# Softmax denominators of the window attention: two half-width products become four quarter-width products, and ScalarE's logarithm and exponential change shape

**Profile.** One profiled execution on the slowest core, in us unless ns is written; L12 is line 12 of the kernel. 1 busy time (PEld: TensorE's weight loads), 2 busy tenths in 40 slices (PEclk: granted clock), 3 DMA queues, 4 the chain that ended last, 5 costly groups with the idle time before them and its releaser, 6 DMA issues.

```text
span 1343.4 us, 23562 instructions; the slowest of 8 cores (1339.1 to 1343.4 us)
## 1 busy us (share of the span) xinstructions
PE 1243.4 (93%) x8506; PEld 671.9 (50%) x8506; DVE 564.2 (42%) x954; ACT 557.6 (42%) x1143; POOL 100.4 (7%) x132
## 2 busy tenths in 40 slices
PE   3779999999999999999999999999999999988993
PEld 2446676453455346445534444456655555533441
DVE  3435442125613542461256445532244555553245
ACT  5544432406524550652353333421246474673221
POOL 0010011000100000010001111100000000000001
PEclk9689999999999999999999999999999999999997
DMA  7866785744754284456438888637644344463856
GB/s 202 163 126 120 159 136 79 116 64 91 157 79 64 77 157 64 79 134 87 67 76 190 185 177 188 143 54 129 88 61 78 52 78 61 64 118 88 153 155 224
DMA packets 117015, 153.98 MB, mean 115 GB/s; under 512 B 5544, under 2 KB 91112, under 8 KB 114680
## 3 DMA queue, kind: packets, MB, share of 16 engines
q0 software_dynamic: 90256, 90.74, 43.7%
q1 hardware_dynamic: 25208, 61.09, 15.5%
q10 hardware_dynamic: 1440, 0.65, 0.2%
HBM read 197.78 MB, written 29.10 MB: 169 GB/s over the span
## 4 chain that ended last, share of the span: by engine, by line
PE 84%; ACT 5%; issue 5%; DVE 3%; DMA 2%; ACTq 1%; DVEq 0%; POOL 0%; SPq 0%; POOLq 0%
PE ps L343 25%; PE ps L663 16%; PE ps L507 9%; PE ps L619 7%; ACT arena L753 4%; PE ps L425 4%; PE ps L402 4%; PE ps L698 2%; PE ps L356 2%; PE ps L437 2%; PE ps L628 2%; PE ps L344 2%; DVE arena L1075 1%; DVE arena L1078 1%; PE ps L373 1%
## 5 line engine op out<-in xcount | busy, mean ns | idle before, releaser
L1075 DVE TENSOR_TENSOR arena<-ps,arena 128x512 f32<-128x512 f32 (+8 forms) x344 | 193.0, 568 | 501.7 <-PE ps L508 151.2
L753 ACT ACTIVATE arena<-arena 128x512 bf16<-128x512 f32 (+9 forms) x363 | 264.7, 751 | 316.2 <-DVE arena L1075 236.9
L343 PE MATMUL ps<-sb_wbuf,arena 128*128 128x512 bf16 (+1 forms) x1710 | 389.7, 380 | 4.1 <-DVE arena L1075 4.1
L753 ACT ACTIVATE arena<-ps 128x512 bf16<-128x512 f32 (+8 forms) x343 | 175.9, 552 | 346.3 <-PE ps L344 117.3
L343 PEld LDWEIGHTS ps<-sb_wbuf,arena 128*128 128x128 bf16 (+1 forms) x1710 | 163.6, 98 | 203.1 <-issue 16.8
L663 PE MATMUL ps<-arena,sb_wbuf 128*128 128x384 bf16 (+1 forms) x1440 | 230.0, 313 | 0.0
L663 PEld LDWEIGHTS ps<-arena,sb_wbuf 128*128 128x128 bf16 x1440 | 138.4, 98 | 83.0 <-issue 12.0
L507 PE MATMUL ps<-arena,sb_wbuf 128*128 128x384 bf16 (+1 forms) x720 | 128.1, 330 | 0.0
L1075 DVE TENSOR_TENSOR arena<-ps,sb_gvec 128x512 bf16<-128x512 bf16 (+4 forms) x142 | 105.1, 776 | 54.5 <-PE ps L357 33.9
L1075 DVE TENSOR_TENSOR arena<-arena 128x1024 bf16<-128x1024 bf16 (+3 forms) x120 | 72.8, 613 | 64.5 <-ACT arena L753 60.1
L619 PE MATMUL ps<-sb_wbuf,arena 128*128 128x512 bf16 x432 | 99.7, 381 | 0.0
(11 more groups left out here) (112 smaller groups left out, 865.1 us busy)
## 6 DMA issues: line engine op xcount, KB each, us to landing
sb_wbuf<-w_in_a POOLq DMA_DIRECT2D x24, 1024.0 KB, 16.6
arena<-xw SPq DMA_DIRECT2D x16, 1024.0 KB, 8.7
sb_wbuf<-w_in_b POOLq DMA_DIRECT2D x16, 1024.0 KB, 14.7
sb_wbuf<-w_in_a POOLq DMA_DIRECT2D x24, 512.0 KB, 19.6
arena<-xw SPq DMA_DIRECT2D x36, 256.0 KB, 7.5
arena<-st_in SPq DMA_DIRECT2D x16, 512.0 KB, 13.5
ssamp<-arena SPq DMA_DIRECT2D x16, 512.0 KB, 2.8
sb_wbuf<-w_out_a POOLq DMA_DIRECT2D x8, 1024.0 KB, 16.5
```

Of the source, the lines that this page charges most:

```text
L343: e.matmul(psum[b][:T, 0:nco], lhsT=xTt[:, k, c0:c0 + T], rhs=wt[:, k, wc:wc + nco], start=k == 0, stop=False)
L753: return e.activation(out=out, in_=in_, func=func, **kw)
L1075: return e.tensor_tensor(out=out, in0=in0, in1=in1, op=op)
```

**Starting point.**

| | us |
|---|---|
| time, median of 3 (lowest to highest) | 1344.95 (1344.16 to 1346.1) |
| time of the profiled execution | 1344.98 |
| its span on the slowest core (cores: 1339.1 to 1343.4) | 1343.4 |
| TensorE busy in it | 1243.4 (93%) |
| VectorE busy | 564.2 (42%) |
| ScalarE busy | 557.6 (42%) |
| stretch 1069 to 1105 (head g = 1 from s = 4 on, 36 us): TensorE, ScalarE busy | 36.00, 22.87 |
| stretch 1142 to 1181 (39 us): TensorE, ScalarE busy | 37.57, 26.54 |
| stretch 1181 to 1226 (g = 3, most of it with `OB`, 45 us): TensorE, ScalarE busy | 35.90, 29.34 |

**Computes.**

```python
s = einsum(q, k) * HEAD_DIM**-0.5 - slopes * dist      # window of 128, causal
m = maximum(max(s), sink)
p = exp(s - m)
denom = sum(p) + exp(sink - m)                         # one learned sink per query head
o = einsum(p / denom, v)
h = h + (o * silu(z)) @ w_out                          # z, q = projections of rmsnorm(h)
```

**Patch.** The denominators of a full step (s < 8) are computed with 32 columns of ones instead of 64, as four products of 256 columns side by side, each into its own 32 rows of bank 7. Rows 32u to 32u+31 then hold the sums of half u // 2 and of the two heads q = u % 2 of it. The logarithm runs in place in PSUM with a sink table re-ordered to match (`esq`), as two instructions of 128 columns instead of four. The exponential reads PSUM and writes `rd` in the old layout, as eight instructions of 32 rows and 256 columns instead of one of 128 rows and 512. The step s = 8 keeps its products, and its logarithm too now runs in place. Bank 7 is freed by the exponential (`rd`) instead of the logarithm (`ld`).

```diff
@@ -145,7 +145,7 @@
         maskc = sbt("maskc", [128, 1184], BF16)
         wgu = sbt("wgu", [16, 1024], BF16)
         gvec = sbt("gvec", [128, 3, 16], F32)
-        sinkT = sbt("sinkT", [128, 16], F32); pmask = sbt("pmask", [128, 1], F32); es = sbt("es", [128, 16], F32); epm = sbt("epm", [128, 1], F32)
+        sinkT = sbt("sinkT", [128, 16], F32); pmask = sbt("pmask", [128, 1], F32); es = sbt("es", [128, 16], F32); esq = sbt("esq", [128, 8], F32); epm = sbt("epm", [128, 1], F32)
         ones = sbt("ones", [128, 2, 64], BF16)
         wglow_f = sbt("wglow_f", [128, 16, 16], F32); wglow = sbt("wglow", [128, 16, 16], BF16)
         rs0 = sbt("rs0", [128, 8], F32); rs1 = sbt("rs1", [128, 10], F32)
@@ -693,10 +693,14 @@
                         for bi in range(2):
                             if bank == 6:
                                 e.wait_ge(*at("pm", g, s, bi))
-                            for half in range(2):
-                                lhsT = vt[:, s + bi, g, :] if bank == 6 else ones[:, 0 if s + bi else 1, :]
-                                mm = e.matmul(psum[b][64 * half:64 * half + 64, :], lhsT=lhsT, rhs=p[:, 2 * bi + half, :],
-                                              start=bi == 0, stop=bi == 1, tile_position=(0, 64 * half))
+                                for half in range(2):
+                                    mm = e.matmul(psum[b][64 * half:64 * half + 64, :], lhsT=vt[:, s + bi, g, :], rhs=p[:, 2 * bi + half, :],
+                                                  start=bi == 0, stop=bi == 1, tile_position=(0, 64 * half))
+                            else:
+                                for u in range(4):
+                                    mm = e.matmul(psum[b][32 * u:32 * u + 32, 0:256], lhsT=ones[:, 0 if s + bi else 1, 0:32],
+                                                  rhs=p[:, 2 * bi + u // 2, 256 * (u % 2):256 * (u % 2) + 256],
+                                                  start=bi == 0, stop=bi == 1, tile_position=(0, 32 * u))
                     else:
                         if bank == 6:
                             e.wait_ge(*at("pm", g, s, 1))
@@ -709,7 +713,7 @@
                                               start=jb == 0, stop=jb == 4, tile_position=(0, 64 * half))
                     mm.then_inc(*done(nm, g, s))
                 freed[6] = ("od", g, s)
-                freed[7] = ("ld", g, s)
+                freed[7] = ("rd", g, s)
 
             def OB(blk, s, T):
                 if s == 0:
@@ -986,6 +990,10 @@
 
             norm2(9)
             act(es[:], sinkT[:], AF.Exp)
+
+            for u in range(4):
+                rows = slice(32 * u, 32 * u + 32)
+                act(esq[rows, :].rearrange("p (g j) -> p g j", j=2), sinkT[rows, :].rearrange("p (g q j) -> p g q j", q=2, j=2)[:, :, u % 2, :], AF.Exp)
             act(epm[:], pmask[:], AF.Exp).then_inc(*done("es"))
             for slot, T in MS:
                 ki = slot % 2
@@ -1031,13 +1039,24 @@
                 n, T = 9 * g + s, HS[s][1]
                 r = rd[n % 2]
                 e.wait_ge(*at("pvd", g, s))
+                if s == 8:
+                    for j in range(4):
+                        ins = act(psum[7][:, j * T:(j + 1) * T], psum[7][:, j * T:(j + 1) * T], AF.Ln, bias=es[:, 4 * g + j:4 * g + j + 1])
+                else:
+                    for j in range(2):
+                        ins = act(psum[7][:, 128 * j:128 * j + 128], psum[7][:, 128 * j:128 * j + 128], AF.Ln, bias=esq[:, 2 * g + j:2 * g + j + 1])
+                ins.then_inc(*done("ld", g, s))
                 if n >= 2:
                     e.wait_ge(*at("oz", *divmod(n - 2, 9)))
-                for j in range(4):
-                    ins = act(r[:, j * T:(j + 1) * T], psum[7][:, j * T:(j + 1) * T], AF.Ln, bias=es[:, 4 * g + j:4 * g + j + 1])
-                ins.then_inc(*done("ld", g, s))
                 e.wait_ge(*at("ld", g, s))
-                act(r[:, 0:4 * T], r[:, 0:4 * T], AF.Exp, scale=-1.0).then_inc(*done("rd", g, s))
+                if s == 8:
+                    ins = act(r[:, 0:4 * T], psum[7][:, 0:4 * T], AF.Exp, scale=-1.0)
+                else:
+                    for u in range(4):
+                        for a in range(2):
+                            r0 = 64 * (u // 2) + 32 * a
+                            ins = act(r[r0:r0 + 32, 256 * (u % 2):256 * (u % 2) + 256], psum[7][32 * u:32 * u + 32, 0:256], AF.Exp, scale=-1.0)
+                ins.then_inc(*done("rd", g, s))
 
             def SQ3(blk, s, T):
                 e.wait_ge(*at("h2", blk, s))
```

**After the run.** New time over old: 1.0127, so slower.

The changed kernel takes 1362.01 us (median of 4 runs, 1361.2 to 1363.85) against 1345.37 us for the kernel before on the same chip: a ratio of 1.0127, 95% interval 1.0109 to 1.0144. It is slower by about 17 us, outside the range of the prediction. (Some executions ran with the cores of one die slowed down: two of the four with the eight exponentials alone, whose times are therefore given for the other two, and elsewhere so few that they move a median by less than 0.5 us; all ratios leave them out.)

What follows compares the result with a forecast made beforehand. TensorE was taken to bound most steps, with ScalarE's chain ending last at a head's SiLU and near the end. 7 us gained and 6 lost gave 1344.0 us, range 1337.5 to 1351.

Steps and rivals of the forecast that it cites:

- the price of a quarter exponential: ScalarE's denominators: eight exponentials at about 0.28 us pitch need 2.3 us, 3.05 with logarithms and wait, 1.2 more per step.
- the gain on TensorE: Products with ones in 32 steps: about 0.49 us shrinks to about 0.25, giving back about 0.23 per step, some 7 us.
- The stalls: Value products waiting: 0.4 us at each of some four short-step runs, about 1 at two SiLUs, 2.4 at the third; about 6.
- the 1344 of the sum: Whole kernel: 7 us gained on TensorE and 6 us lost to stalls nearly cancel, leaving 1344 us.
- The other side: An exponential of 32 rows costs 0.35 us: 0.5 more per step, short and output-projection steps at ScalarE's pace, about 1351 us.

**Why the prediction was wrong.**

**The main cause.** The kernel became about 17 us slower (1362.01 us against 1345.37) because eight exponentials of 32 rows and 256 columns, in place of one of 128 rows and 512, make ScalarE's denominators last 3.8 us per step instead of 1.9, and the next value product waits for their result: TensorE waited 25.6 us for it in the attention steps instead of 10.5. With the same narrow products but only two exponentials (1.38 us per step; denominators not spread to the right heads) the kernel took 1341.35 us, 3.8 us less than before. With the old products and eight exponentials (3.83 us per step) it took 1362.4 to 1363.5 us, the whole loss. The logarithm in place, one exponential out of PSUM and the later release of the bank of the sums, alone, left the time at 1344.99 against 1345.13 us.

**The step that failed first: the price of a quarter exponential.** The prediction put eight exponentials of 32 rows and 256 columns at 0.28 us each and 2.3 us together, 3.05 us with the logarithms. They took 3.08 us together, 0.385 each, and 3.8 with the logarithms. Its figure came from exponentials that follow each other on the same rows and overlap by about 0.1 us. That figure was right for such a sequence: two of 128 rows and 256 columns start 0.28 us apart (0.66 us for both, 381 ns for one). But in the change the rows read or the rows written are different each time, and there each exponential started only when the last had ended. With eight that kept their rows pairwise, the starts stood 0.28 and 0.37 us apart in turn. The Trainium skill, "ScalarE: Activation LUTs", section "What ACT_TABLE_LOAD costs", states that back-to-back ACTIVATEs overlap by about 93 ns; the trace agrees where the rows stay (0.381 - 0.28 = 0.10 us) and not where they change.

**The second: the gain on TensorE.** The prediction took 0.23 us per step and 7 us in all. Measured from the first value product to the next unit, a step fell from 0.99 to 0.89 us, so 0.10, which is 3.2 us in 32 steps; the kernel with the narrow products and two exponentials gained 3.8 us in all, with 1.1 us less waiting. The four old products with ones took 0.53 us and the eight new ones 0.34, instead of the 0.49 and 0.25 that the prediction assumed, and they started 0.09 us later after the values, at the place where the width of the products now changes from 64 columns to 32. The Trainium skill, "TensorEngine Tiling (Array Packing)", "Key Properties", says that changing the tiling mode drains TensorE; the 0.09 us fit that, but no run changes the mode alone, so that they are its price is not shown.

**What held.** That TensorE bounds most steps, that ScalarE's result returns to it by way of the next value product, and that the short steps and the SiLUs are where it does so, was right. The stalls, 6 us for denominators of 3.05 us, were also about the right size: with six exponentials (one half not spread) the denominators took 2.91 us, and TensorE waited 5.0 us more than before (15.5 against 10.5), 1.08 us of it at each of the first two SiLUs, where the prediction had about 1. That kernel took 1349.24 us, 4.2 above the one before: 3.2 gained instead of 7, 5.0 waited, and about 3.5 lost to a lower clock that the prediction had no term for (5.3 together, an estimate; its attention steps end 4.7 us later than before, at 1229.88 instead of 1225.18). So at the assumed price of an exponential the change would still have come out near 1349 us, slower than before and not at the 1344 of the sum.

**The other side was seen, and too cheap.** The prediction's case of 0.35 us per exponential had short steps and output projections at ScalarE's pace and 1351 us. At 0.385 the loss against the kernel with two exponentials was 20.7 us (1362.01 - 1341.35). From 2.91 to 3.81 us of denominators the time rose by 12.8 us: over 32 steps ScalarE had 29 us more to do, and nearly half of it showed. In the short steps its idle time fell from 1.73 to 0.55 us, so there was little left in which to catch up after a SiLU; TensorE's waits behind the three were 2.85, 2.86 and 4.19 us. In the steps with an output projection, ScalarE's square had 1.96 us of idle time ahead of it before and none at the same place after.

**A part of the loss was a lower clock, a term that the prediction left at nothing.** After some of these waits TensorE was granted 0.50 of its clock for a while (1167 to 1173 us, where 15 products took 3.92 us instead of 2.54). Averaged over the four heads the granted clock was 0.98, 1.00, 0.95 and 0.97, where it had been 1.00 throughout. At 0.50 for the missing part this is about 14 us at half speed (4% of 77.0, 10% of 72.2 and 6% of 60.0 us), an estimate of 7 us lost if TensorE was busy in them. Its busy time gives much the same: it grew from 255.8 to 258.8 us in the attention steps though its products had become 3.2 us shorter, which leaves about 6.2. The account closes: 15.1 us more waiting, less 3.2 for shorter products, plus 6.2 to 7, is 18.1 to 18.9, and the attention steps took 18.4 us longer. No run took the waits away and left the lower clock, so these 6 to 7 us are worked out and not isolated.

**What to carry to other kernels.**

Work moved off the busiest engine is paid for where it lands: before it moves, follow the receiver's result to the next wait of the busiest engine, and compare the added time with the idle time of the shortest step, not with the average share. An instruction's price in a sequence is its duration less its overlap with the one before, and the overlap must be read from a sequence that changes rows in the same way; here 0.28 us became 0.385, and eight of them per step turned a gain of 4 us into a loss of 17. Splitting one exponential of 128 rows into eight of 32 rows does not divide its time, since one of 256 columns lasted as long with 32 rows as with 128: 0.63 us became 3.08.

**What the runs showed of the hardware.**

- On ScalarE, an exponential of 256 columns out of PSUM took 367 to 381 ns on average, whether it had 32 rows (367 to 376), 64 (373) or 128 (381). The next one started 0.28 us after it if it read and wrote the same rows, and 0.37 to 0.385 us after it in every sequence where the rows read, the rows written or both were others; reordering the eight so that two in a row wrote the same rows left them at 3.09 us.
- On TensorE, eight products of 256 columns, four of them side by side in 32 columns each, took 0.34 us where four of 512 columns, two side by side in 64 each, took 0.53; but coming from products of 64 columns they started 0.09 us later than products of 64 columns did.
- The logarithm in place in PSUM costs no more than with SBUF as its target: 1.14 us for four of 128 columns against 1.17 into SBUF.
- The granted clock was about 0.50 behind waits of TensorE of 2.85 and 4.19 us in the changed kernel, at 1022.8 us (four value products in 1.07 us instead of 0.62) and at 1168.6 us. But a wait of 2.86 us at 1099.63 left it at 1.00, and it fell behind one of 1.71 us at 1209.5 (0.72 from 1209.4 to 1215.6, an output projection's 15 products in 5.03 us instead of 3.34). A wait of 1.89 us ahead of the last step's products was followed by a lower clock in the kernel before (15 products in 5.03 us) and by the full clock in the one with six exponentials (3.34 us), as the stretches behind them show, in this order:

```profile
1226.30:1232.00 5.70, 5.70 (x56) 2.37 (x60) 0.88 (x3) 1.13 (x5) 0.00 (x0) 0.70 0.70 233
...
1231.00:1236.70 5.70, 5.69 (x86) 2.88 (x87) 2.19 (x7) 1.79 (x7) 0.59 (x1) 1.00 0.66 209
```

So the length of the last wait does not decide it, and what does is open.
